# Block 1's first gate in half products, and the order of casts, gates and one load around it, in a hybrid decoder layer on eight cores

### What is the reference?

```python
h = rmsnorm(x, g_norm)
proj = h @ w_in                        # (1024 -> 3200), split into
bg_a, cg_a, v_a, z_a, a_b, g_b, z_b, q_x, z_x = parts
out_a = bg_a * dwconv3(cg_a * v_a) * silu(z_a)
u_b = a_b * sigmoid(g_b)
out_b = silu(layernorm(dwconv31(u_b))) * silu(z_b)
out_x = cross_attn(q_x, mk, mv) * silu(z_x)      # mk, mv = rmsnorm(mem) @ w_mk, w_mv
y = rmsnorm(x + concat(out_a, out_b, out_x) @ w_out, g_final)
```

### Which lines change?

TensorE computes block 1's first gate and value chunk in two halves of 256 positions each; the first half of the gate goes ahead of the transposes of the block's last tile. VectorE does the samples' gate after the four copies to hT, not between them, and each cast of the memory's weights one or two places earlier. GpSimd issues the first of the three loads of group A's columns ahead of the inverse roots of the two memory tiles, the other two behind them.

```diff
 (tensor_program)
                     for t in range(3):
                         project_s(*S_BANKS[t])
                         transposes("p", 1, t)
+
+                    project(1, "gb", 0, slice(0, 256))
                     transposes("p", 1, 3)
-
-                    for j in range(3):
+                    project(1, "ab", 0, slice(0, 256))
+                    project(1, "gb", 0, slice(256, 512))
+                    project(1, "ab", 0, slice(256, 512))
+                    for j in (1, 2):
                         project(1, "gb", j)
                         project(1, "ab", j)
-                        if j:
-                            transposes("m", 0, j - 1)
+                        transposes("m", 0, j - 1)
                     memory_kv()
 (vector_program)
                     scale_x("p", 1, 2)
-                    glu_s()
                     copy_h("p", 1, 1)
                     scale_x("p", 1, 3)
                     copy_h("p", 1, 2)
                     copy_h("p", 1, 3)
+                    glu_s()
                     cast_w(13)
+                    cast_w(14)
                     scale_x("m", 0, 0)
+                    cast_w(15)
                     glu(1, 0)
                     scale_x("m", 0, 1)
-                    cast_w(14)
+                    cast_w(16)
                     glu(1, 1)
                     copy_h("m", 0, 0)
-                    cast_w(15)
                     glu(1, 2)
                     copy_h("m", 0, 1)
-                    cast_w(16)
 (pool_program)
-                    for k in PREP[5:11]:
+                    for k in PREP[5:9]:
                         rsqrt_x(*k)
 
                     on.wait_ge(*w_loaded(13))
-                    for i in range(3):
+                    load_wa(0)
+                    for k in PREP[9:11]:
+                        rsqrt_x(*k)
+                    for i in (1, 2):
                         load_wa(i)
```

### What does the profiler show before the change?

The page is one execution under the profiler, slowest core; times in us unless marked ns, Lnnn a source line. Parts: engine busy times, 40 slices in busy tenths (PEclk is TensorE's granted clock), DMA queues, the critical chain, the costliest instruction groups (busy, mean ns, idle before and its releaser), DMA issues.

```text
span 363.0 us, 7259 instructions; the slowest of 8 cores (358.2 to 363.0 us)
## 1 busy us (share of the span) xinstructions
PE 316.2 (87%) x2366; PEld 161.5 (44%) x2400; DVE 239.2 (66%) x467; ACT 163.0 (45%) x350; POOL 59.0 (16%) x112
## 2 busy tenths in 40 slices
PE   0499959798799999889999999999899999989991
PEld 0364454344454444355664454455434444444440
DVE  0634494538798655799996524698986731788974
ACT  2553443059312368750703264972522324950331
POOL 3363124100102240021002031012001110001021
PEclk9999987999999999999999999999999999999998
DMA  6999999999969899994000969994001369620014
GB/s 178 274 328 306 284 318 201 133 186 187 170 152 311 132 217 200 228 281 124 2 6 6 228 118 213 266 305 116 0 3 58 88 135 296 234 66 0 2 58 173
DMA packets 27636, 59.75 MB, mean 165 GB/s; under 512 B 3280, under 2 KB 13664, under 8 KB 27584
## 3 DMA queue, kind: packets, MB, share of 16 engines
q1 hardware_dynamic: 21456, 47.73, 47.2%
q0 software_dynamic: 5280, 10.87, 18.1%
q10 hardware_dynamic: 864, 0.69, 0.8%
HBM read 57.38 MB, written 12.34 MB: 192 GB/s over the span
## 4 chain that ended last, share of the span: by engine, by line
PE 54%; DVE 19%; issue 11%; DMA 10%; ACT 2%; SPq 1%; DVEq 1%; POOL 1%; POOLq 0%; ACTq 0%
PE pb L430 26%; PE pb L515 14%; DMA stg<-w_in 7%; PE pb L440 5%; DMA yq<-xp 3%; DVE acc L1102 2%; DVE p L1063 2%; DVE hT L1023 2%; PE pb L541 2%; DVE sza L1107 2%; DVE stg L1076 1%; PE pb L460 1%; DVE cb L1090 1%; DVE acc L1098 1%; DVE yy L1135 1%
## 5 line engine op out<-in xcount | busy, mean ns | idle before, releaser
L430 PE MATMUL pb<-hT,win 128*128 128x512 bf16 (+1 forms) x787 | 180.7, 382 | 8.1 <-DVE hT L1023 2.9
L430 PEld LDWEIGHTS pb<-hT,win 128*128 128x128 bf16 x816 | 78.7, 100 | 97.5 <-issue 16.8
L515 PE MATMUL pb<-wout,u 128*128 128x512 bf16 x251 | 55.7, 379 | 1.0 <-DVE u L1141 0.9
L840 ACT ACTIVATE yq<-stg 128x1024 bf16<-128x1024 f32 x17 | 18.0, 1057 | 54.7 <-DVE stg L1164 54.7
L515 PEld LDWEIGHTS pb<-wout,u 128*128 128x128 bf16 x256 | 24.7, 98 | 30.5 <-issue 1.8
L1054 DVE TENSOR_REDUCE nmx<-pb 128x2 f32<-128x512 f32 x32 | 20.6, 685 | 17.9 <-PE pb L451 16.8
L1164 DVE TENSOR_TENSOR stg<-stg,pb 128x512 f32<-128x512 f32 x34 | 23.0, 685 | 13.1 <-PE pb L515 12.8
L809 ACT ACTIVATE p<-pb,nmx 128x256 bf16<-128x256 f32 x64 | 30.0, 510 | 3.2 <-DVE nmx L1054 3.2
L1155 DVE SCALAR_TENSOR_TENSOR stg<-stg,rs,gfin 128x1024 f32<-128x1024 f32 (+1 forms) x18 | 21.9, 1223 | 9.7 <-POOL rs L1403 9.7
L440 PE MATMUL pb<-u,w 128*32 128x512 bf16 x384 | 22.9, 380 | 0.0
L1400 POOL TENSOR_SCALAR rs<-ss 128x1 f32<-128x1 f32 x17 | 4.6, 271 | 111.8 <-ACT yq L840 111.8
(11 more groups left out here) (152 smaller groups left out, 389.6 us busy)
## 6 DMA issues: line engine op xcount, KB each, us to landing
stg<-xp SPq DMA_DIRECT2D x16, 512.0 KB, 10.2
yp<-stg SPq DMA_DIRECT2D x15, 512.0 KB, 9.5
stg<-w_in SPq DMA_DIRECT2D x13, 512.0 KB, 12.4
xpr<-xp SPq DMA_DIRECT2D x12, 512.0 KB, 11.9
u<-ud SPq DMA_DIRECT2D x36, 135.0 KB, 4.9
win<-w_in POOLq DMA_DIRECT2D x3, 1024.0 KB, 19.6
stg<-w_mem SPq DMA_DIRECT2D x4, 512.0 KB, 13.6
wout<-w_out POOLq DMA_DIRECT2D x1, 2048.0 KB, 38.0
```

Source lines behind the costliest of these rows:

```text
L430: i = pe.matmul(p[:, cols], lhsT=win[:, c, k, :], rhs=hT[b % 2][:, k, cols], start=(k == 0), stop=(k == 7))
L515: i = pe.matmul(banks[t, half][:], lhsT=o[:, k, t * 128:(t + 1) * 128], rhs=wout[:, k, half * 512:(half + 1) * 512], start=(k == 0), stop= ...
L840: act.activation(out=yq[2], in_=x_res((b, t))[0], func=AF.Square, accum_out=ss2[:, n % 4:n % 4 + 1]).then_inc(c_sq2, 1)
```

### How long did it take before?

| | |
|---|---|
| Time, median of 3 runs | 366.24 us (364.01 to 366.27) |
| The profiled execution's own time | 364.54 us |
| Its span on the slowest core (core 6) | 363.0 us |
| Spans of the 8 cores | 358.2 to 363.0 us |
| TensorE matmul busy | 316.2 us (87%) |
| VectorE busy | 239.2 us (66%) |
| ScalarE busy | 163.0 us (45%) |
| Chain that ended last, by engine | PE 54%, DVE 19%, issue 11%, DMA 10% |

### What happened to the run time?

Run time went up by 0.83%.

| | before | after |
|---|---|---|
| Time, median of 20 runs | 364.80 us | 367.85 us |
| Ratio after to before, 95% interval | | 1.0083 (1.0065 to 1.0102) |
| The profiled execution's own time | 364.54 us | 367.06 us |
| Span of the slowest core | 363.0 us (core 6) | 365.5 us (core 4) |
| PE busy, DVE busy | 316.2, 239.2 us | 317.0, 239.5 us |

The change made the kernel slower by 0.83%. The work of the engines is the same; what grew most in the chain is the share of transfers.

What follows compares the result with a forecast made beforehand. The prediction took the chain of waits through VectorE to bound this and later blocks: TensorE about 5 us ahead, 4.0 us at the memory products, about half staying to the end. It gave 364.0 us, between 361.3 and 367.2.

Steps and rivals of the forecast that it cites:

- Half products in TensorE's holes: At the seam between the two blocks, halves fill TensorE's waits: 1.0 + 1.9 us, and 2.4 more if the clock holds.
- Memory's rows limit what arrives: Memory's first rows land only at 56.67; with landings unmoved the memory products start at about 66.4 instead of 70.42.
- The moved load shares the transfer engines with memory's rows and may hold them back by 2 to 5 us.: Group A's first load, issued near 50 instead of 61.33, may delay memory's rows 2 to 5 us; about half of 4.0 stays.
- The load's price, some 6 us of all engines: The moved load's 1 MB, priced from the software queue's 18.1% of 363 us for 10.87 MB, is some 6 us.
- What stays reaches the end.: About half of the 4.0 us at the memory products reaches the kernel's end, since the same chain binds later blocks.
- The way to a slower end, 368 us: Memory's rows land 5 to 6 us late, TensorE stands at the transpose, the clock falls again: 368 us.

### Why was the prediction wrong?

The prediction was 364.0 us (361.3 to 367.2), a gain of about half of 4.0 us on the 366.24 us of the first three runs; 20 runs put the kernel before at 364.80 us and the changed one at 367.85 us, 0.83% slower.

The main cause: the first casting load of group A's columns, issued about 9 us earlier, holds up the transfers that SyncE had queued. The last piece of the convolution's window u then falls into the time of GpSimd's other loads and lands 28.4 us after its issue, where it took 9.3 before, and TensorE waits for it 3.0 to 6.2 us on every core. With that load alone put back the kernel took 364.12 us beside 367.74 for the kernel before on the same chip (ratio 0.9902, 1.0% faster); with that load alone moved in the kernel before, 371.20 us (1.0092). So the rest of the change wins about 1.0%, and the load costs about 1.8% on top of it. In the kernel before it costs 0.9%: there TensorE reaches the third convolution later, and three cores wait, not eight.

- **Half products in TensorE's holes, "about 5 us ahead".** Right. From the first scaling of block 1's tiles to the end of its first four gate and value products it was 19.5 us (44.23 to 63.75) before and 14.0 us (43.74 to 57.69) after, 5.6 us less. The granted clock, 0.51 and so near its lower level of the two in the 5 us behind the stand before, was at the full level, 1.00, from 52 to 60 us after.
- **Memory's rows limit what arrives, about 4.0 us with landings unmoved and half of it expected.** Nearly right: 2.8 us were won at the memory products. The clock can account for the missing 1.2 us: after the stand of 2.11 us ahead of memory's transpose it was 0.72 on average from 60 to 66 us, and 16 products took 5.30 us, where they took 3.62, 1.7 less, with the load put back, at clock 1.00.
- **"The moved load shares the transfer engines with memory's rows and may hold them back by 2 to 5 us."** This is the step that failed: the mechanism was right and the victim wrong. Memory's first rows were ready at 56.53 us (56.67 before). They stood in SyncE's queue ahead of the twelve pieces of u. GpSimd's wait for a memory weight ended at 49.3, the load started at 52.29, 3.0 us later (the profile shows no reason), and its packets moved only behind 56 us, when memory's first rows had landed. What the load took away was taken from what stood last in SyncE's queue: seven of the twelve pieces of u were still to land when the next casting loads were issued at 61.49. On this core their issues also stretched from 8.66 to 12.36 us; on three others they did not (8.2 to 9.3 us), and the last piece still took 27.3 to 28.9 us to land. The sum had no term for u, since nothing waited for it in the trace before; its slack was not looked up.
- **The load's price, some 6 us of all engines.** Right for the load by itself, but not the whole price. Counted from the first scaling of block 1's tiles on each run's slowest core, the last piece of u landed after 20.1 us in the kernel before and after 21.5 with the early load put back. With the load early and the later casting loads held until u had landed (0.9946 of the time before), it landed after 27.3: some 6 us for the load itself. The rest, to 41.3 in the changed kernel, comes from the later loads: from 62 to 86 us the casting loads had 77.6% of the engines' time and all of SyncE's transfers 22.1%. The medians over the eight cores say the same: 20.8, 20.9, 27.2 and 40.2 us.
- **"What stays reaches the end."** With the load put back it did (0.9902), less a stand of 2.8 us near 154 us that is new on that run's slowest core. In the changed kernel the gain ended at the third convolution: it ended 44.9 us after the first scaling of block 1's tiles, against 41.4 before. Of these 3.5 us more, and the 2.8 us lost again, 4.7 are the wait and 1.5 the convolution itself, 3.40 us instead of 1.91 at a clock of 0.54 after the wait. A landing, not TensorE's lead, set that moment.
- **The way to a slower end, 368 us.** The number is near the measured 367.85 by luck: it was to come from memory's rows 5 to 6 us late, and they were not late. TensorE did stand 2.11 us at the transpose, and the clock did fall, but after that the lead was still 2.8 us; the loss came at the third convolution.

The Trainium skill, "DMA: Bandwidth & Descriptors", section on queues, rings and completion order, says that each DMA engine goes round between the queues that have work, a packet at a time. The trace agrees from 62 to 86 us: 1438 packets of the casting queue and 1290 of SyncE's, near one to one. The engine time of a packet differs by about three: 77.6% of 24 us on 16 engines for 1438 packets is 0.21 us each, 22.1% for 1290 is 0.07 us. From 52 to 62 us the counts were 234 to 1212, but the casting queue moved nothing before 56 us; from 58 to 62 us they were 218 to 254.

### What carries over to other kernels?

Before a load is moved earlier, list what is still queued on the other queues at its new time, and take the slack of the last item, not of the first. Here the last piece of u had some 19 us of slack, enough for the 6 us that the moved load took by itself, and it still came 4.7 us too late. A piece that slips into a stretch of long casting loads is late by much more than the moved load's own time: 6 us became some 20. And test the parts of a bundled change alone: here three parts together won 1.0% and the fourth lost 1.8%; what each of the three won by itself was not measured.

### What did the runs show of the hardware?

- Small transfers queued beside large casting loads get few bytes through: from 62 to 86 us the casting queue moved 2.86 MB and SyncE's 1.17 MB, and the last piece of u, 135 KB, took 26.9 to 29.1 us to land on the eight cores, 9.3 in the kernel before on its slowest core.
- The length of one stand did not tell whether the clock fell: after 2.67 us of idle ahead of the same transpose, in the run with the load put back, it stayed at 1.00; after 2.11 us, in the changed kernel, it was 0.72 over the next six microseconds. What decides it was not looked into.
